# Key cache stored feature-major, waits placed at first use, and a reordered head, in an eight-core streaming encoder layer

**Trace summary.** The page is one execution under the profiler, slowest core; times in us unless marked ns, Lnnn a source line. Parts: engine busy times, 40 slices in busy tenths (PEclk is TensorE's granted clock), DMA queues, the critical chain, the costliest instruction groups (busy, mean ns, idle before and its releaser), DMA issues.

```text
span 4264.2 us, 71899 instructions; the slowest of 8 cores (4258.0 to 4264.2 us)
## 1 busy us (share of the span) xinstructions
PE 3994.1 (94%) x23928; PEld 2006.1 (47%) x23928; DVE 1887.0 (44%) x3404; ACT 1626.7 (38%) x3087; POOL 386.0 (9%) x610
## 2 busy tenths in 40 slices
PE   5899899996999999999999999999999999999887
PEld 2444444443444444454444444454444444445445
DVE  2444443443354444445444454444444444444443
ACT  3344243441243434334344434334343433434321
POOL 1101101000010100101010010101010010101000
PEclk9999999998999999999999999999999999999999
DMA  8698766564453534435353534535353443535646
GB/s 176 131 168 198 183 168 208 162 212 160 146 188 127 192 136 165 161 136 191 135 200 127 186 138 144 188 122 200 136 196 134 152 175 135 187 134 178 164 131 240
DMA packets 122293, 704.64 MB, mean 165 GB/s; under 512 B 13416, under 2 KB 18536, under 8 KB 61928
## 3 DMA queue, kind: packets, MB, share of 16 engines
q1 hardware_dynamic: 108528, 625.33, 42.5%
q0 software_dynamic: 13296, 67.38, 9.8%
q10 hardware_dynamic: 120, 7.34, 0.4%
HBM read 691.31 MB, written 83.39 MB: 182 GB/s over the span
## 4 chain that ended last, share of the span: by engine, by line
PE 86%; DMA 4%; DVE 4%; issue 3%; ACT 3%; POOL 0%; another core or an unknown queue 0%; SPq 0%; DVEq 0%; ACTq 0%; POOLq 0%
PE psd L373 54%; PE psd L380 23%; PE psT L419 3%; PE psS L399 3%; PE psO L439 2%; DMA wring<-wsc 1%; PE psd L388 1%; DMA wsc<-wring 1%; ACT pr L658 1%; DMA xbuf<-xp 1%; DVE psS L777 1%; ACT junk L620 1%; DVE arena L921 0%; PE psT L462 0%; DMA xst<-xp 0%
## 5 line engine op out<-in xcount | busy, mean ns | idle before, releaser
L373 PE MATMUL psd<-xT,wring 128*128 128x512 bf16 (+1 forms) x10880 | 2432.9, 375 | 30.9 <-DVE va L902 23.7
L373 PEld LDWEIGHTS psd<-xT,wring 128*128 128x128 bf16 x10880 | 1021.5, 98 | 1099.2 <-issue 71.5
L380 PE MATMUL psd<-wring,arena 128*128 128x512 bf16 x2904 | 670.3, 379 | 11.1 <-DVE arena L921 11.1
L658 ACT ACTIVATE pr<-psS,nmx 128x640 bf16<-128x640 f32 (+5 forms) x512 | 376.0, 734 | 559.4 <-DVE nmx L777 374.2
L917 DVE SCALAR_TENSOR_TENSOR sa<-sa,psd 128x512 f32<-128x512 f32 (+1 forms) x374 | 251.3, 672 | 648.5 <-ACT sa L725 647.4
L666 ACT ACTIVATE pT<-psT 128x640 bf16<-128x640 bf16 (+4 forms) x512 | 325.4, 635 | 523.1 <-PE psT L419 481.4
L777 DVE CUSTOM_DVE_ANT_1 psS<-psS,bias 128x640 f32<-128x640 f32 x336 | 278.2, 828 | 437.2 <-PE psS L399 437.0
L725 ACT ACTIVATE sa<-psd 128x512 f32<-128x512 f32 (+1 forms) x374 | 217.8, 582 | 556.8 <-PE psd L373 440.8
L380 PE MATMUL psd<-wring,xT 128*128 128x512 bf16 x1728 | 392.1, 385 | 36.5 <-DMA wring<-wsc 35.4
L380 PEld LDWEIGHTS psd<-wring,arena 128*128 128x128 bf16 x2904 | 267.7, 98 | 291.0 <-issue 13.6
L1009 POOL TENSOR_SCALAR vae<-var 128x1 f32<-128x1 f32 x198 | 60.6, 306 | 2959.2 <-ACT junk L620 2958.4
(11 more groups left out here) (89 smaller groups left out, 2664.6 us busy)
## 6 DMA issues: line engine op xcount, KB each, us to landing
wring<-wsc SPq DMA_DIRECT2D x390, 1024.0 KB, 5.0
wring<-wsc SPq DMA_DIRECT2D x91, 768.0 KB, 4.3
wring<-wt POOLq DMA_DIRECT2D x52, 1024.0 KB, 11.0
xbuf<-xp SPq DMA_DIRECT2D x64, 512.0 KB, 9.4
yp<-xbuf SPq DMA_DIRECT2D x64, 512.0 KB, 8.4
xst<-xp SPq DMA_DIRECT2D x60, 512.0 KB, 9.4
wsc<-wring SPq DMA_DIRECT2D x26, 1024.0 KB, 10.3
wring<-wt POOLq DMA_DIRECT2D x11, 768.0 KB, 9.6
```

Source lines behind the costliest of these rows:

```text
L373: ins = e.matmul(psf[b].ap(0, [[1, g.n]]), lhsT=wu(k0 + kc, c0, 128), rhs=rhs.ap(kc * 512, [[1, g.n]]), start=(kc == 0), stop=(kc == nk - 1))
L380: ins = e.matmul(psf[b].ap(0, [[1, 512]]), lhsT=lhs.ap((k0 + kc) * 512 + sub * 128, [[1, 128]]), rhs=wu(kc, 0, 512), start=(first and kc = ...
L658: e.activation(out=pr[k % 2].ap(c0, [[1, w]]), in_=slot(g.t, k).ap(c0, [[1, w]]), func=AF.Exp, scale=-1.0, bias=nmx.ap(k % 2, [[1, 1]]), a ...
```

**Old kernel.**

| | before |
|---|---|
| time, median of 3 | 4265.77 us |
| the profiled execution: its time | 4265.81 us |
| its span, slowest core | 4264.2 us |
| spans of the eight cores | 4258.0 to 4264.2 us |
| granted TensorE clock, mean of the span | 0.984 to 0.985 |
| TensorE (PE) busy | 3994.1 us, 94% |
| VectorE (DVE) busy | 1887.0 us, 44% |
| ScalarE (ACT) busy | 1626.7 us, 38% |
| GpSimd (POOL) busy | 386.0 us, 9% |
| share of the final chain: PE / DMA / DVE / issue / ACT | 86% / 4% / 4% / 3% / 3% |

**Task.**

```python
def mixer(xn, conv_prefix, attn_fn, w_in, w_conv, w_conv_out, w_attn_out, w_out):
    proj = xn @ w_in                       # cb, cc, ch, q, k, v, ga, gb
    cv, conv_state = causal_conv(cc * ch, conv_prefix, w_conv)
    ya = (cb * cv) @ w_conv_out
    o, new_k, new_v = attn_fn(heads(q), heads(k), heads(v))   # own chunk and the 8 before, 8 heads of 64
    yb = o.reshape(B, L, ATT_DIM) @ w_attn_out
    merged = jax.nn.sigmoid(ga) * ya + jax.nn.sigmoid(gb) * yb
    return merged @ w_out, conv_state, new_k, new_v
# trunk, one layer:
x = x + mixer(rmsnorm(x, g_mix), ...)
x = x + (jax.nn.silu(xn @ w_ff1) * (xn @ w_ff3)) @ w_ff2      # xn = rmsnorm(x, g_ffn)
y = rmsnorm(x, g_final)
# prompt_attn returns k[:, -512:], v[:, -512:]
# sample_attn returns concatenate([cache_k, k])[:, -512:], and v likewise
```

**Change tried.**

- Keys are stored as they stand in PSUM after the feature-major product, 128 features by the tile's frames, into an output `kp` of that order (and `kn` for the sample's new rows); the host transposes them. The second product is gone.
- The waits of TensorE for q, keys and values, which stood ahead of each body's segments, move to the first scores or values that read them; the wait of the last feed-forward product for all hidden blocks is split by group.
- The O step of a group of eight heads comes at the end of the list position p + 7 and no longer p + 5.
- In the first tile of every stream the scores use the two banks of `psS` in turn; the products always turn through four banks.
- The copy of the old cache rows, two transfers of 4 streams each at tile 3 from ScalarE's queue, becomes eight transfers of one stream, one at the start of each of the bodies 4 to 11, with rows of 2 KB.
- At the head the first weight cast is issued once a quarter of x is there, the next four when the third quarter is; the bias table and the staged x wait for weights. Weight stores are issued two units earlier.

```diff
             if k % 8 == 7:
-                at[p + 5].append(("O", k // 8))
+                at[min(last, p + 7)].append(("O", k // 8))
         order = {"O": 0, "V": 1, "T": 2, "S": 3}
...
     convo = dout("convo", [128, 64])
-    kp = dout("kp", [PB, KVR, AD])
+    kp = dout("kp", [PB, 4, 128, KVR])
     vp = dout("vp", [PB, KVR, AD])
-    ks = dout("ks", [SB, KVR, AD])
+    ks = dout("ks", [SB, KVR - SL, AD])
+    kn = dout("kn", [4, 128, SB * SL])
     vs = dout("vs", [SB, KVR, AD])
...
         psb = [TT(psd_b, [128, 4096], 1024 * i) for i in range(4)]
-        psS = [pst("psS", 1024)[0], psf[2]]
+        psS = pst("psS", 1024)[0]
         _, psT = pst("psT", 512)
...
+        def two_slots(t):
+            return geos[t].prompt and geos[t].ti == 0
+
         def slot(t, k):
...
-            return psS[k % 2 if t == 0 else 0]
+            return TT(psS.h, [128, 1024], 512 * (k % 2) - (512 - 128 * (k // 8)) if two_slots(t) else 0)
...
         def tensor_program(e):
-            c = {"pe": 0, "bank": 0, "banks": 2}
+            c = {"pe": 0, "bank": 0}
             held = {}
...
                 b = c["bank"]
-                c["bank"] = (b + 1) % c["banks"]
+                c["bank"] = (b + 1) % 4
                 open_bank(b, emptied)
...
                 ps = slot(g.t, k)
-                open_bank(("S", k % 2 if g.t == 0 else 0), (s_ex, UB[g.t] + k + 1))
+                done = UB[g.t] + k - (1 if two_slots(g.t) and k >= 1 else 0)
+                if done > 0:
+                    e.wait_ge(s_ex, done)
                 if g.prompt:
...
                     hc = h // 2
+                    if s == 0 and h % 2 == 0:
+                        e.wait_ge(s_q, 8 * g.t + 2 * hc + 2)
+                        e.wait_ge(s_kT, 4 * g.t + hc + 1)
                     for (col, w, ring) in score_pieces(g, s):
...
                     q = qz.ap(p * 1024 + s * 128, [[1, 128]])
+                    if s == 0:
+                        e.wait_ge(s_q, 8 * g.t + 2 * p + 2)
+                        e.wait_ge(s_kT, 4 * g.t + p + 1)
                     e.matmul(ps.ap(0, [[1, 512]]), lhsT=q, rhs=kT.ap(p * 1024 + (s % 2) * 512, [[1, 512]]),
...
                         open_bank("O", (s_on, 4 * g.t + s + 1))
+                        e.wait_ge(s_va, 4 * g.t + s + 1)
                     e.wait_ge(s_pt, UB[g.t] + k + 1)
...
                         open_bank("O", (s_oT, 4 * g.t + 2 * s + 2))
+                        e.wait_ge(s_va, 4 * g.t + s // 2 + 1)
                     e.wait_ge(s_pt, UB[g.t] + k + 1)
...
                     for m in range(4):
-                        features(wu, 0, m * 128, nx, xT0, 8, (s_kT, 4 * (t + 1) + m + 1), "k", t + 1, m)
-                    if nx.storing:
-                        for sub in range(nx.subs):
-                            b = turn((s_st, n_st[t + 1, "k", sub]), "kst", t + 1, sub)
-                            close(tokens(wu, sub, xT0, 0, 8, b), "kst", t + 1, sub)
+                        emptied = (s_st, n_st[t + 1, "k", m]) if nx.storing else (s_kT, 4 * (t + 1) + m + 1)
+                        features(wu, 0, m * 128, nx, xT0, 8, emptied, "k", t + 1, m)
                     free(t, "k")
...
                     free(t, "v")
-                    e.wait_ge(s_q, 8 * (t + 1) + 8)
-                    e.wait_ge(s_kT, 4 * (t + 1) + 4)
-                    e.wait_ge(s_va, 4 * (t + 1) + nx.subs)
...
                         wu = weights(t, f"w2_{hf}_{kg}")
+                        if hf == 0 and sub == 0:
+                            e.wait_ge(s_hh, 22 * t + k0 + nk)
                         if kg == 0:
-                            if hf == 0 and sub == 0:
-                                e.wait_ge(s_hh, 22 * t + 22)
                             turn((s_x2, 8 * t + g.subs * hf + sub + 1), "w2", t, hf, sub)
...
                     steps(t, pos)
-                if t < 0:
-                    held[2] = held[3] = (s_ex, 32)
-                    c["banks"] = 4
...
                 nx = geos[t + 1] if t + 1 < NT else None
-                if t == 3:
-                    for (dst, src) in ((ks, ck), (vs, cv)):
-                        e.dma_start(out=bass.AP(dst, 0, [[KVR * AD, SB], [1, (KVR - SL) * AD]]),
-                                    in_=bass.AP(src, SL * AD, [[KVR * AD, SB], [1, (KVR - SL) * AD]])
-                                    ).then_inc(d_roll, 16)
+                if 4 <= t < 12:
+                    i = (t - 4) // 2
+                    dst, src, rows = (ks, ck, KVR - SL) if t % 2 == 0 else (vs, cv, KVR)
+                    e.dma_start(out=bass.AP(dst, i * rows * AD, [[AD, KVR - SL], [1, AD]]),
+                                in_=bass.AP(src, (i * KVR + SL) * AD, [[AD, KVR - SL], [1, AD]])).then_inc(d_roll, 16)
                 if nx:
...
                     if nx.storing:
-                        for sub in range(nx.subs):
-                            store_copy(t + 1, "k", sub, bank("kst", t + 1, sub))
+                        for m in range(4):
+                            src = bank("k", t + 1, m)
+                            e.wait_ge(s_kT, 4 * (t + 1) + m + 1)
+                            store_copy(t + 1, "k", m, nx.n, src)
                 if g:
...
                     for sub in range(nx.subs):
-                        store_copy(t + 1, "v", sub, bank("v", t + 1, sub))
+                        store_copy(t + 1, "v", sub, 512, bank("v", t + 1, sub))
                 for pos, seg in enumerate(SEGS[t]):
...
         def gpsimd_program(e):
-            for n in range(NS):
-                cast_load(e, n)
             e.memset(sa[0].ap(0, [[1, 128]]), 0.0).then_inc(s_pset)
...
-            for sub in range(4):
+            e.wait_ge(d_x[0], 16)
+            cast_load(e, 0)
+            root(0, 0, 0)
+            e.wait_ge(d_x[2], 16)
+            for n in range(1, NS):
+                cast_load(e, n)
+            for sub in range(1, 4):
                 root(0, 0, sub)
...
-            def store_kv(t, which):
+            def store_keys(t):
+                g = geos[t]
+                for m in range(4):
+                    k = n_st[t, "k", m]
+                    i = (k - 1) % 4
+                    e.wait_ge(s_st, k)
+                    dst = (bass.AP(kp, (g.seq * 4 + m) * 128 * KVR, [[KVR, 128], [1, KVR]]) if g.prompt else
+                           bass.AP(kn, m * 128 * SB * SL, [[SB * SL, 128], [1, SB * SL]]))
+                    e.dma_start(out=dst, in_=st[i].ap(0, [[1, g.n]])).then_inc(d_st[i], 16)
+
+            def store_values(t):
                 g = geos[t]
                 for sub in range(g.subs):
-                    k = n_st[t, which, sub]
+                    k = n_st[t, "v", sub]
                     i = (k - 1) % 4
...
                     if g.prompt:
-                        e.dma_start(out=bass.AP((kp, vp)[which == "v"], (g.seq * KVR + sub * 128) * AD,
-                                                [[AD, 128], [1, AD]]), in_=st[i].ap(0, [[1, 512]])).then_inc(d_st[i], 16)
+                        e.dma_start(out=bass.AP(vp, (g.seq * KVR + sub * 128) * AD, [[AD, 128], [1, AD]]),
+                                    in_=st[i].ap(0, [[1, 512]])).then_inc(d_st[i], 16)
                     else:
                         for j in range(2):
-                            e.dma_start(out=bass.AP((ks, vs)[which == "v"], ((2 * sub + j) * KVR + KVR - SL) * AD,
-                                                    [[AD, 64], [1, AD]]),
+                            e.dma_start(out=bass.AP(vs, ((2 * sub + j) * KVR + KVR - SL) * AD, [[AD, 64], [1, AD]]),
                                         in_=st[i].ap(0, [[1, 512]], p0=64 * j, pn=64)).then_inc(d_st[i], 16)
...
             load_x(0)
+            e.wait_ge(d_wc[1], 16)
             e.dma_start(out=bias.ap(384, [[320, NH], [1, 256]]), in_=bass.AP(rbt, 0, [[NH * 256, 128], [1, NH * 256]])
                         ).then_inc(d_bias, 16)
+            e.wait_ge(d_wc[2], 16)
             stage_x(1, (0, 1))
...
                 nx = geos[t + 1] if t + 1 < NT else None
-                if USE[n] == cast_uses(kind) - 1:
-                    store_unit(n)
+                for early in (range(3) if n == 0 else (n + 2,)):
+                    if early < len(UNITS) and USE[early] == cast_uses(UNITS[early][1]) - 1:
+                        store_unit(early)
                 ahead = n + NS
...
                 if kind == "k" and nx.storing:
-                    store_kv(t + 1, "k")
+                    store_keys(t + 1)
                 elif kind == "v" and nx.storing:
-                    store_kv(t + 1, "v")
+                    store_values(t + 1)
                 elif kind == "w2_1_1" and t + 2 < NT:
...
             e.dma_start(out=bass.AP(convo, 0, [[64, 128], [1, 64]]), in_=keep.ap(0, [[1, 64]])).then_inc(d_cs, 16)
-            e.wait_ge(d_roll, 32)
+            e.wait_ge(d_roll, 128)
             for i in range(4):
...
                              for o in convo], axis=0)[None]
```

(23 more changed lines are left out.)

**Estimate beforehand.** TensorE, busy 94% of the span, was taken to bound the kernel. The terms' gains summed to 162 us, which taken from 4265.8 us gave about 4104 us, 8 times in 10 within 4060 to 4160 us.

**After the run.** Faster: a run takes 3.2% less time than it did.

The kernel after takes 0.9679 of the time before, 95% interval 0.9647 to 0.9711: its profiled execution took 4136.74 us against 4265.81 us, and its span is 4135.2 us against 4264.2 us.

What follows compares the result with a forecast made beforehand.

Steps and rivals of the forecast that it cites:

- The second key product: In four prompt tiles and the sample tile: dropping its 18 groups of 8 matmuls, 1.73 us each, gives 31 us.
- The head: At the kernel's start: with transfers ordered, x comes sooner but the weights are then missing; an estimated gain of 9 us.
- the output transposes: Two list positions later, nearly all of their 43.7 us wait for the normalised output goes: a gain of 38 us.
- the first body: Body -1, held by two banks and by the latency of the steps: four banks give an estimated 22 us.
- the waits for values and hidden blocks: TensorE's waits of 23.7 and 11.1 us move behind work that needs neither: gains of 22 and 8 us.
- The old rows: At tile 3, the one copy causes 32 of TensorE's 35.4 us of weight-load waits; one-stream transfers are expected to hide.
- removed waits come back at the next step: The milder way to miss, for the kernel as a whole: 4190 us, with no chance of its own given.

**Why the prediction was right in direction, and where its terms missed.**

The forecast was 4104 us within 4060 to 4160 us; the kernel takes about 4137 us, 129 us less than before, where 162 us less was forecast. It rested on TensorE as the engine that sets the time (busy 94% of the span before), and that held. The main causes of the gain are three. The copy of the old cache rows, put back as two large transfers in body 3, gives back 41 us. The second key product, put back (with two banks in the first body, which changed nothing), gives back 32 us. The weight stores at their old time give back 16 us. The head gave 17.7 us (start to the first output transpose), the output transposes about 7 us, and the first body lost 2 us on the cores compared; that leaves some 17 us, which no run took apart, for the waits for values and hidden blocks and all the rest.

The second key product was forecast at 31 us, from 18 groups at 1.73 us. Measured: 32 us. TensorE is on the chain there; the four bodies that each prepare a stream's last tile became 5.2 to 7.5 us longer with the product put back, against 6.9 us of products.

The old rows were forecast at 32 us of waiting. The wait was as read (34.6 us with the copy put back), the cost 41 us. Part of the difference is the clock, which the sum had left out: the granted clock fell to 0.50 in the idle time and was 0.79 over the first 10 us of work behind it, so that 64 products took 15.85 us where 72 take 15.54 us without the wait, some 2 us. The remaining 4 us or so were not followed. Weight loads took 39.5 us to land beside the copy and 4.8 us without it, though the two go through different issuing queues (SyncE's and ScalarE's). The Trainium skill, page "DMA: Bandwidth & Descriptors", section "Queues, rings and completion order", says that all queue rows share the same 16 DMA engines, which take turns between them; the 39.5 us agree. The old transfers have an outermost count of 4, and in the last 4 us of the longer wait the DMA engines were busy 0.24 of their time. The same page, section "Why a DMA increments its semaphore by 16 and not by 1", says that the outermost dimension sets how many engines a transfer uses; 0.24 is close to 4 of 16 and agrees. But that form was not the main thing: all eight new-form transfers issued together still made TensorE wait 27.0 us and cost 29 us. Bytes at one time cost most of it; the 12 us that would be left for the form are less than the runs resolve.

The output transposes were forecast to give 38 us, since two list positions would cover a wait of at most 2.1 us for the normalised output. This is the step that failed most: about 7 us came (43.7 and 8.8 us of waits before, 44.8 and 0.9 us after). The wait for the normalisation did go, but the transposes then waited as long for ScalarE's copy of the next head's probabilities. I had read the wait as a distance in TensorE's list; it was a delay in two other queues. VectorE's normalisation stands ahead of the next score minimum, the exponential waits for that minimum, and the copy stands behind the exponential; in the gates stretch ScalarE's squares stand ahead of it. Moving the transposes three positions further left no wait at them outside the first body and put 38.8 us at the value products, and the kernel took 4130.3 us, only some 6 us less. The forecast had named this way to miss (removed waits come back at the next step) and priced it at 4190 us. Moving the normalisation behind the minimum and shortening the squares (which leaves out part of the output) brought 37 us and left 2.4 us of waits outside the first body. The two were moved in one run; that the normalisation counts in the feed-forward stretch and the squares in the gates stretch is read from the traces. The Trainium skill, page "PSUM — Partial Sum Buffer", section "Engine vs sequencer instructions", calls the queues of ScalarE and VectorE strictly first in, first out; the copy that starts only after the exponential and the tanh ahead of it agrees.

The first body was forecast to give 22 us from four banks instead of two. It gave nothing: 73.0 us between its first and last output transpose before, 75.1 us after, and 75.1 us with two banks put back. Those are single cores; over all eight the stretch takes 71.2 to 73.6 us before and 71.4 to 75.1 us after, so the 2 us between them mean little. The same 334 products kept TensorE busy 52.23 us before at a granted clock of 0.86, and 55.62 us after at 0.82. The step took idle TensorE (busy 37.09 of 53 us) for a lack of banks. The trace of the kernel after shows one thing that it waits for instead; core 1, in order of time:

```profile
97.44 0.49 DVE L960 TENSOR_SCALAR sb<-u,cst 128x512 f32<-128x512 f32 x1
98.03 1.60 DVE L968 SCALAR_TENSOR_TENSOR sb<-u,cst,sb 128x512 f32<-128x512 f32 x2
98.35 0.33 PE L408 MATMUL psS<-kT,qz 128*128 128x256 bf16 x2
...
99.92 0.56 DVE L784 CUSTOM_DVE_ANT_0 psS<-psS,bias,far 128x320 f32<-128x320 f32 x1
...
100.68 0.58 ACT L663 ACTIVATE pr<-psS,nmx 128x384 bf16<-128x384 f32 x1 [4.67 <-DVE nmx L784]
...
101.99 0.33 PE L431 MATMUL psT<-ident,pr 128*128 128x128 bf16 x3 [3.31 <-ACT pT L671]
```

The score products run at 98.35 us, but VectorE is still at the convolution and takes the minimum at 99.92; ScalarE waits 4.67 us and TensorE 3.31 us. That this order, and not the banks, sets the pace of the whole body is argued from such stretches; no run moved the convolution.

The waits for values and hidden blocks were forecast at 30 us. The waits named so fell by 33 us in all (29.2 to 7.5 us and 11.1 to 0), but a wait for a free score slot grew from 1.0 to 20.9 us, 13.7 us of it after the head. This too looks like a removed wait that came back at a later step; no run tested it. The eight bodies from 4 to 13 that store no keys gained 12.3 us together, 1.5 us each, what the output transposes gave included.

The head was forecast at 9 us and gave 17.7 us: TensorE's first wait fell from 33.9 to 14.5 us, and 7.2 us of that came back as a wait for a score slot, as the bias table still lands only at 46.6 us. The weight stores were not in the sum at all; they gave 16 us. Before, TensorE waited 18.1 us in two waits in bodies 1 and 2 for banks that VectorE had not emptied. GpSimd had to wait for a store of weights to end before it might cast the next ones (three such waits there, 37.8 us, the longest 20.5 us), and its additions for the gated branches stood behind that. With the stores late again, GpSimd waits 18.02 us for a store, VectorE then 9.38 us for GpSimd's addition and TensorE 8.12 us for VectorE.

So what was missing, 31 us at the output transposes, 24 us in the first body and some 13 us at the other waits (30 us less the 17 us left over), was half made up by 9 us more at the old rows, 9 us more at the head, 1 us more at the key product and 16 us from the stores; that is why the time is 33 us above the forecast and not further. That these made up for the rest is luck: the stores and the clock had no term in the sum, and the head's gain was sized at half of what it was.

**What to carry to other kernels.**

When a wait names a producer, follow that producer's queue back before moving the consumer: an engine that works in order passes its delay to the next consumer, and a later place in the consumer's list only renames the wait. Test that by moving one instruction in the late engine's queue. And a background copy is better cut into pieces that are spread over the kernel (here 896 KB in each of eight bodies, landing in some 10 us) than sent at once: another queue did not keep it out of the way of the loads.

**What the runs showed of the hardware beyond the forecast.**

A copy of 7.34 MB from device memory to device memory through ScalarE's queue made weight loads of 1024 KB through SyncE's queue land in 39.5 us (median) instead of 4.8 us, and in 32.9 us when it was cut into eight transfers issued together. TensorE's granted clock fell to 0.50 in the wait that followed and was 0.79 over the first 10 us of work behind it, so this stall cost more than its idle time (64 products in 15.85 us, against 72 in 15.54 us). By the page of the profile, the ScalarE queue's packets for these bytes were 120 before and 256 after: rows of 2 KB that lie side by side did not become packets of 2 KB but of some 29 KB (7.34 MB by 256).
